# Attention scores: two half-array products side by side, or one full-array run with zero-padded keys

### What does this kernel compute?

```python
def gqa_block(q, k, v):          # 8 query heads, 2 key heads, head size 64
    s = jnp.einsum('bqkgd,bskd->bkgqs', q, k).astype(jnp.float32) * (HEAD_DIM ** -0.5)
    p = jax.nn.softmax(s, axis=-1).astype(v.dtype)
    return jnp.einsum('bkgqs,bskd->bqkgd', p, v)

def diff_block(q, k, v, lam):    # 4 heads, each with two queries and two keys of size 64
    s = jnp.einsum('bqhmd,bshmd->bhmqs', q, k).astype(jnp.float32) * (HEAD_DIM ** -0.5)
    p = jax.nn.softmax(s, axis=-1)
    p = p[:, :, 0] - lam * p[:, :, 1]
    return jnp.einsum('bhqs,bshe->bqhe', p.astype(v.dtype), v)
```

### What does the change do?

Keys are kept twice after they are turned: once with the first head's 64 partitions filled and zeros in the other 64 (`k_low`), once the other way round (`k_high`). ScalarE copies the low half out of PSUM and VectorE the high half, in place of one ScalarE copy of all 128 partitions; GpSimd writes the zeros during `project_attention`. A score product then takes all 128 partitions of the queries against `k_low` and then against `k_high`, in pieces of 384, 256, 256 and 384 columns, with no wait inside the step. Both heads now have the same order of keys, so the weighing of a "diff" step is one instruction in place of two. The context steps still use the halves. To make room, the modulation slabs of `project_attention` move and are loaded in two halves each, into memory in front of the old area that was the scratch of the software DMA queue, and the loads of small parameters move from that queue to SyncE's. `mod_groups` takes a slab as two halves; the products are the same.

```diff
...
@@ -180,8 +177,10 @@
         self.lr = at("lr", [P, T], x0 + 51200)
         self.g_t = [at(f"g_t{i}", [P, T], x0 + 53760 + 2560 * i) for i in range(3)]
         self.g_e = [at(f"g_e{i}", [P, T], x1 + 2560 * i) for i in range(2)]
-        self.gmod = [at(f"gmod{j}", [P, KT, W256], 8192 * j) for j in range(2)]
-        self.gmrow = at("gmrow", [P, W256], 16384)
+        front = -15360
+        self.gmod = [[at(f"gmod{j}{r}", [P, 4, W256], x) for r, x in enumerate(pair)]
+                     for j, pair in enumerate(((front, front + 4096), (front + 8192, x0 + 57344)))]
+        self.gmrow = at("gmrow", [P, W256], front + 12288)
         self.g_s = [at(f"g_s{u}", [P, NCH, P], 5120 * u) for u in range(4)]
         self.g_ker = at("g_ker", [P, 4, TT, P], x0 + 51200)
         self.g_am = at("g_am", [P, 2, 2, 2, P], x1 + 10240)
@@ -196,6 +195,10 @@
         self.rq = at("rq", [P, 8, TT, P], x1)
         self.glr = at("glr", [P, TT, BW], x1 + 20480)
         self.kv = at("kv", [P, 11, TT + 1, P], x0)
+        spare = [at(f"k{i}", [P, TT + 1, P], 3072 * i) for i in range(6)]
+        self.k_low = {"gqa": [self.kv[:, 8, :, :], self.kv[:, 10, :, :]], "diff": [x[:, :, :] for x in spare[2:6]]}
+        self.k_high = {"gqa": [spare[1][:, :, :], spare[0][:, :, :]],
+                       "diff": [at(f"k_high{j}", [P, TT + 1, P], front + 3072 * j)[:, :, :] for j in range(4)]}
         a = x0 + 33792
         self.r_sq = at("r_sq", [P, 2 * T], a)
         self.r_t = at("r_t", [P, 2 * T], a + 5120)
...
@@ -942,7 +946,9 @@
              4: [(3 + c, m.rq, 4 + c, TT, 0, 3) for c in range(2)],
              5: [(2 + 2 * c, m.rq, 6 + c, TT, 0, 4) for c in range(2)],
              6: [(c, m.kv, 8 + 2 * c, TT + 1, 1, 5) for c in range(2)],
-             8: [(c, m.kv, c, TT + 1, 2 + c // 2, 6 + c // 2) for c in range(4)]}
+             8: [(c, m.kv, c, TT + 1, 0, 6 + c // 2) for c in range(4)]}
+    k_of = [("gqa", 0, 1), ("gqa", 1, 0)] + [("diff", j, j) for j in range(4)]
+    first_k = sum(len(turns[s]) for s in (3, 4, 5))
 
     def consumed(s):
@@ -955,8 +961,9 @@
         def _(sp):
 
             def load_mod(j):
-                sp.dma_start(m.gmod[j % 2][:, :, :], k_tiles(d["w_mod"], L, mods[j] * W256, W256)
-                             ).then_inc(m.sem(f"mod_loaded{j % 2}"), 16)
+                w = by_halves(k_tiles(d["w_mod"], L, mods[j] * W256, W256))
+                for half in range(2):
+                    sp.dma_start(m.gmod[j % 2][half][:, :, :], w[half]).then_inc(m.sem(f"mod_loaded{j % 2}"), 16)
 
             load_mod(0)
             load_mod(1)
@@ -989,6 +996,22 @@
                 for j in range(2):
                     sp.wait_ge(m.sem(f"attention_mod{j}"), 16)
 
+        @block.gpsimd
+        def _(pool):
+            zeroed = m.sem("keys_zeroed")
+            for x in m.k_high["gqa"]:
+                pool.memset(x[0:HD, :, :], 0.0).then_inc(zeroed, 1)
+            for x in m.k_low["diff"]:
+                pool.memset(x[HD:P, :, :], 0.0).then_inc(zeroed, 1)
+            for j, x in enumerate(m.k_low["gqa"]):
+                pool.wait_ge(m.sem("turned"), first_k + j + 1)
+                pool.wait_ge(m.sem("k_stored0"), 16)
+                pool.memset(x[HD:P, :, :], 0.0).then_inc(zeroed, 1)
+            pool.wait_ge(m.sem("mod_used"), len(mods))
+            for x in m.k_high["diff"]:
+                pool.memset(x[0:HD, :, :], 0.0).then_inc(zeroed, 1)
+            pool.wait_ge(zeroed, 12)
+
         @block.scalar
         def _(act):
             def load_caches():
@@ -1054,10 +1077,15 @@
                             act.wait_ge(m.sem("turned"), turn + 1)
                             if stored:
                                 act.wait_ge(m.sem(f"k_stored{stored - 1}"), 16)
-                            nc.scalar.activation(buf[:, b, 0:tiles, :].rearrange("p t c -> p (t c)"),
-                                                 m.ps[:, 6:8, :].rearrange("p b c -> p (b c)")[:, 0:tiles * P], ACT.Copy,
-                                                 scale=(HD ** -0.5 if turn < 8 else 1.0)
-                                                 ).then_inc(m.sem("turned_copied"), 1)
+                            src = m.ps[:, 6:8, :].rearrange("p b c -> p (b c)")[:, 0:tiles * P]
+                            if turn < first_k:
+                                ins = nc.scalar.activation(buf[:, b, 0:tiles, :].rearrange("p t c -> p (t c)"), src, ACT.Copy,
+                                                           scale=HD ** -0.5)
+                            else:
+                                kind, j, _ = k_of[turn - first_k]
+                                ins = nc.scalar.activation(m.k_low[kind][j][0:HD, :, :].rearrange("p t c -> p (t c)"),
+                                                           src[0:HD, :], ACT.Copy)
+                            ins.then_inc(m.sem("turned_copied"), 1)
                             turn += 1
                 if s in units_at and slabs[s][2]:
                     act.wait_ge(m.sem("tile_copied"), 5 * group[s] + 5)
@@ -1125,6 +1153,12 @@
                     done = order.step(sum_mod(nc, m, 5, W256, 2, len(mods)))
                     dve.wait_ge(*done)
                     order.step(add_mod_bias(nc, m, L, 2 * mods[0], len(mods)))
+                for turn in {6: (8, 9), 8: (10, 11, 12, 13)}.get(s, ()):
+                    kind, _, j = k_of[turn - first_k]
+                    dve.wait_ge(m.sem("turned"), turn + 1)
+                    src = m.ps[:, 6:8, :].rearrange("p b c -> p (b c)")[HD:P, 0:(TT + 1) * P]
+                    nc.vector.tensor_copy(m.k_high[kind][j][HD:P, :, :].rearrange("p t c -> p (t c)"), src
+                                          ).then_inc(m.sem("high_copied"), 1)
                 for q in units_at.get(s, ()):
                     norm(q)
...
@@ -1165,15 +1199,18 @@
                                 pe.wait_ge(m.sem("caches"), 6 * 16)
                             if turn:
                                 pe.wait_ge(m.sem("turned_copied"), turn)
+                            if turn > first_k:
+                                pe.wait_ge(m.sem("high_copied"), turn - first_k)
                             for t in range(tiles):
-                                to = POS[t] if turn < 4 else t
+                                to = POS[t] if turn < 4 else t if turn < first_k else KEY_AT[t]
                                 last = nc.tensor.transpose(m.ps[:, 6 + to // 4, (to % 4) * P:(to % 4 + 1) * P],
                                                            buf[:, b, t, :], m.cst[:, K_ID:K_ID + P])
                             last.then_inc(m.sem("turned"), 1)
                             turn += 1
 
 
-KEYS = [[0, 1, 2, 3, TT], [TT, 0, 1, 2, 3]]
+KEYS = [0, 1, 2, 3, TT]
+KEY_AT = [0, 1, 2, 3, 5, 4]
 
 
 def attention(nc, m, d, L, nxt):
@@ -1247,7 +1284,7 @@
     def both(s):
 
         flat_set = score_set(s)
-        return bass.AP(flat_set.tensor, flat_set.offset, [list(flat_set.ap[0]), [896, 2], [1, T]])
+        return bass.AP(flat_set.tensor, flat_set.offset + P, [list(flat_set.ap[0]), [T, 2], [1, T]])
 
     def quad(s):
@@ -1292,28 +1329,22 @@
                     pe.wait_ge(m.sem("exp_done"), 2 * (s - 2) + 2)
                 low, high = slice(0, 64), slice(64, 128)
                 if qt < CTX:
-                    if kind == "gqa":
-                        qb, pos, kb = j, POS[qt], ((8, 10), (10, 8))[j // 2]
-                    else:
-                        qb, pos, kb = 4 + j, qt, (j, j)
-                    nc.tensor.matmul(m.ps[:, b + 1, 0:P], m.rq[low, qb, pos, :], m.kv[low, kb[0], TT, :],
-                                     start=True, stop=True).then_inc(m.sem("tail_scored"), 1)
-                    nc.tensor.matmul(m.ps[:, b + 2, :], m.rq[high, qb, pos, :],
-                                     m.kv[high, kb[1], 0:4, :].rearrange("p t c -> p (t c)"), start=True, stop=True)
-                    nc.tensor.matmul(m.ps[:, b, :], m.rq[low, qb, pos, :],
-                                     m.kv[low, kb[0], 0:4, :].rearrange("p t c -> p (t c)"), start=True, stop=True)
-                    pe.wait_ge(m.sem("tail_scored"), sum(x[1] < CTX for x in steps[:s + 1]))
-                    last = nc.tensor.matmul(m.ps[:, b + 1, 384:512], m.rq[high, qb, pos, :], m.kv[high, kb[1], TT, :],
-                                            start=True, stop=True)
+                    q = m.rq[:, j, POS[qt], :] if kind == "gqa" else m.rq[:, 4 + j, qt, :]
+                    k = j // 2 if kind == "gqa" else j
+                    for keys, first, n, to, at in ((m.k_low, 0, 3, b, P), (m.k_low, 3, 2, b + 1, 0),
+                                                   (m.k_high, 0, 2, b + 1, 2 * P), (m.k_high, 2, 3, b + 2, 0)):
+                        last = nc.tensor.matmul(m.ps[:, to, at:at + n * P], q,
+                                                keys[kind][k][:, first:first + n, :].rearrange("p t c -> p (t c)"),
```

(50 more changed lines are left out.)

### What did one profiled run look like?

How to read it: one execution, slowest core, us unless ns; L and a number is a source line. 1 busy time by engine, 2 the same in 40 slices (tenths; PEclk the granted TensorE clock), 3 DMA queues, 4 the chain that set the end, 5 groups by cost and what they waited for, 6 DMA issues and landing times. The chain is left out here.

```text
span 2386.1 us, 40526 instructions
## 1 busy us (share of the span) xinstructions
PE 2310.7 (97%) x16311; PEld 2139.7 (90%) x16311; DVE 1495.4 (63%) x2403; ACT 1065.7 (45%) x2121; POOL 194.7 (8%) x160
## 2 busy tenths in 40 slices
PE   7999999899999999999999999999999999999999
PEld 5877877799999999999997777778999999999998
DVE  5335568677664865747643565787676658467473
ACT  5433357644442642524346333674444345344252
POOL 1330000100003000000215200010000110000000
PEclk9999999999999999999999999999999999999999
DMA  9225440122225223232231163102222432323222
GB/s 299 96 68 172 143 152 28 45 80 80 75 94 159 63 79 88 81 98 68 93 125 53 51 199 120 33 1 71 80 80 80 159 81 73 105 62 98 65 73 84
DMA packets 246666, 224.01 MB, mean 94 GB/s; under 512 B 6945, under 2 KB 232305, under 8 KB 245969
## 3 DMA queue, kind: packets, MB, share of 16 engines
q1 hardware_dynamic: 242528, 219.25, 29.7%
q0 software_dynamic: 480, 0.66, 0.3%
q10 hardware_dynamic: 3472, 1.52, 0.2%
HBM read 211.70 MB, written 9.70 MB: 93 GB/s over the span
## 5 line engine op out<-in xcount | busy, mean ns | idle before, releaser
L2352 ACT ACTIVATE ring_high<-raw 128x512 fp32r<-128x512 f32 (+1 forms) x278 | 158.1, 609 | 250.0 <-PE ps L2706 150.4
L2492 DVE TENSOR_TENSOR ring_low<-raw,ring_high 128x512 fp32r<-128x512 f32 (+1 forms) x278 | 204.5, 761 | 69.3 <-ACT ring_high L2352 65.1
L2771 PE MATMUL ps<-hH,ring_low 128*128 128x320 f32 x640 | 197.9, 309 | 0.3
L2771 PE MATMUL ps<-hH,ring_high 128*128 128x320 f32 x640 | 197.8, 309 | 0.0
L2771 PE MATMUL ps<-hL,ring_high 128*128 128x320 f32 x640 | 197.8, 309 | 0.0
L1564 DVE SCALAR_TENSOR_TENSOR xT<-ps,mod,xT 128x512 f32<-128x512 f32 (+1 forms) x128 | 64.0, 545 | 193.4 <-PE ps L2706 193.4
L359 PE MATMUL ps<-wH,hL 128*128 128x512 f32 (+1 forms) x460 | 176.5, 384 | 5.2 <-DVE wL L871 2.6
L359 PE MATMUL ps<-wH,hH 128*128 128x512 f32 (+1 forms) x460 | 171.0, 372 | 0.0
L2706 PE MATMUL ps<-gH,ring_low 128*128 128x320 f32 x704 | 160.9, 310 | 0.3 <-DVE xT L1564 0.3
L2706 PE MATMUL ps<-gL,ring_high 128*128 128x320 f32 x704 | 160.4, 309 | 0.0
L2706 PE MATMUL ps<-gH,ring_high 128*128 128x320 f32 x704 | 160.3, 309 | 0.0
(11 more groups left out here) (384 smaller groups left out, 6194.8 us busy)
## 6 DMA issues: line engine op xcount, KB each, us to landing
raw<-in_w_in SPq DMA_DIRECT2D x56, 1024.0 KB, 5.4
raw<-in_w_ffn_in SPq DMA_DIRECT2D x88, 512.0 KB, 5.2
gmod<-in_w_mod SPq DMA_DIRECT2D x24, 1024.0 KB, 8.6
raw<-in_w_ffn_out SPq DMA_DIRECT2D x16, 1024.0 KB, 5.1
b_raw<-in_w_branch SPq DMA_DIRECT2D x22, 512.0 KB, 4.4
head_w<-in_w_mod SPq DMA_DIRECT2D x8, 1024.0 KB, 12.4
modw<-in_w_mod SPq DMA_DIRECT2D x8, 1024.0 KB, 7.6
raw<-in_w_out SPq DMA_DIRECT2D x8, 1024.0 KB, 5.8
```

The source lines that it names most:

```text
L2352: nc.scalar.activation(ring_block(m.ring_high, b, src.shape[1], src.shape[2]), src, ACT.Copy).then_inc(m.sem("w_high"), 1)
L2492: nc.vector.tensor_tensor(ring_block(m.ring_low, b, nk, cols), src, ring_block(m.ring_high, b, nk, cols).bitcast(F32), ALU.subtract).then_ ...
L2771: last = nc.tensor.matmul(m.ps[:, plan.banks[n, 0][BANK[what]], 0:HALF], w[:, k, :], a[:, k, :], start=(first and k == 0 and q == 0), stop ...
```

### What were the times without the change?

| | before |
|---|---|
| time, median of 3 runs | 2390.17 us (2383.72 to 2390.27) |
| the profiled execution's own time | 2387.86 us |
| its span in the trace | 2386.1 us |
| TensorE busy | 2310.7 us, 97% |
| VectorE busy | 1495.4 us, 63% |
| ScalarE busy | 1065.7 us, 45% |
| GpSimd busy | 194.7 us, 8% |
| mean granted TensorE clock | 0.992 of full speed |

### Did it help?

New time over old: 1.0171, so slower.

| | before | after |
|---|---|---|
| time, median | 2390.22 us (4 runs, 2383.72 to 2393.3) | 2430.69 us (4 runs, 2427.58 to 2432.23) |
| the profiled execution's own time | 2387.86 us | 2430.32 us |
| its span | 2386.1 us | 2428.5 us |
| TensorE busy | 2310.7 us | 2358.2 us |
| VectorE busy | 1495.4 us | 1501.9 us |

The ratio is 1.0171 (95% interval 1.0148 to 1.0195): the change makes the kernel 1.7% slower, by 40.5 us between the medians. The forecast was 2431 us.

The account below looks back on a forecast made before the run. The prediction took TensorE to bound the kernel's attention, with score columns passing one after the other. It summed 2390 + 48 - 8 + 1 = 2431 us, range 2413 to 2445.

Parts of the forecast that it names:

- TensorE sets the pace in attention: In attention TensorE is busy 78.77 of 80 us, so time added to a score product lengthens the stage.
- 48 - 8 = 40: Attention stages: +48 us from 64 score steps at +0.75 us each, less 8 us that fill existing TensorE waits.
- A step goes from 1.38 to 2.13 us: Attention score step on TensorE: 1280 columns, two passes, 0.83 ns per column, nothing beside them; +0.75 us in 64 steps.
- The strongest way to be wrong: Full-array score passes of 256 and 384 columns stream twice as fast: step 1.07 us, kernel 2370 us; chance of faster 0.04.
- Eight of the 48 us fill waits: TensorE in attention: 8 us taken back, from 6.0 us of waits for turned-weight copies and a little at stage ends.
- Second keys, zeroing and the moved loads: perhaps +1 us: Outside the scores: second copy of turned keys, their zeroing and the moved small loads add perhaps 1 us together.
- the gap of 0.10 us: Ahead of each old score step, after its four transposes: about 0.10 us lost, counted in the 1.38 us.

### Why was the prediction right?

The main cause of the added 40.5 us is the overlap lost on TensorE. Before, the scores of two heads ran at the same time on the two halves of the array's rows, and the 1280 columns of a step (128 queries of two heads), in two passes, took 1.28 us, with a gap of 0.10 us ahead. With all rows taken by one head's product and zeros under the other, the same columns pass one after the other: 2.15 us. The kernel before with only its score products widened to the whole array took 2433.13 us against 2388.92, and the changed kernel with only its scores put back on the halves took 2393.83 against 2430.69.

- **"TensorE sets the pace in attention"**: right. It was busy for 78.77 of 80 us before and 79.07 after, and the two attention stages grew by 22.4 and 18.5 us, 40.9 together, where the prediction had 48 - 8 = 40.
- **"A step goes from 1.38 to 2.13 us"**: right; the trace shows 2.15. The rate, 0.83 ns per column and pass taken from two sizes of pass, held for passes of 256 and 384 columns on 128 rows (0.84). The strongest way to be wrong, twice that rate on the whole array, did not happen. The Trainium skill, "TensorEngine Tiling (Array Packing)", section "Key Properties", says that tiles operate independently; the halves' passes that start between one another in these traces agree.
- **"Eight of the 48 us fill waits"**: the size is right, the reason only in part. 64 steps of 0.77 us are 49.3 us, and 40.9 arrived, so 8.4 did not. TensorE's idle time in the two stages fell by 4.6 us. The waits that the prediction named, for the copies of turned weights, gave 2.0 of that (from 6.0 to 4.0). Up to 1.7 us are the clock's, an estimate: the kernel before had 10 us at a mean granted clock of 0.83 in its second attention stage, and the changed kernel had no such stretch there. Where the rest went was not traced, so that 8 came out is partly luck.
- **"Second keys, zeroing and the moved loads: perhaps +1 us"**: not shown wrong, but two things in it were not foreseen. The start became 5.4 us shorter in the profiled pair, for the most part because small parameters no longer held up VectorE and the weight split behind it; moving those loads alone made the kernel before 3.7 us faster (2385.19 against 2388.92). The linear attention, merge and projections took 5.7 us longer. Of this only 1.9 us, in waits for VectorE's copy of the high keys, can be laid to the change: with the scores of the kernel before widened and nothing else touched, the same stages took 4.6 us longer as well. The gains and losses of the two parts alone, 44.2 - 3.7 us, come to the 40.5 measured, but that they meet so closely is at least partly chance: the changed kernel with its scores back on the halves was 4.9 us slower than the kernel before, although its loads were moved, and its score pieces of 256 and 384 columns, 0.10 us a step slower than the old ones, explain some 4 to 6 us of the 8.6 between.
- **What the wider product gives back** was in the sum only as the gap of 0.10 us. With all four products run on one half, one after the other, the kernel took 2458.17 us, the step 2.35 us, and the gap was again 0.10: going to a half and back costs about 0.29 us a step beside the whole array, some 18 us of the 27.5 above the changed kernel; in the execution that was profiled the rest went with a lower granted clock, whose cause is open. The halves side by side show the same gap, and still win, since their overlap is worth more. The same section of the Trainium skill states: "Mode switching requires drain"; the later start of half-array scores behind the transposes (0.20 us after the last of them, against 0.11 with the whole array) agrees, and the 0.29 us are this case's own number.

### What carries over to other kernels?

Padding a short contraction with zeros to fill the array does not make its columns pass faster: here columns set the time of a pass, not rows (0.83 ns per column on 64 rows, 0.84 on 128), so two half-height products side by side took 1.38 us with their gap, where one after the other on the whole array they took 2.15. Before such a change count the columns that pass one after the other, and read the cost per column from two sizes of pass already in the trace. When a change also moves loads or copies, price each as its own term: the moved loads alone were worth -3.7 us here, and the total hid it. And compare stages that nobody touched: between two traces they differed by 4.6 us, more than some of the terms at issue.

### What was not expected of the hardware?

Four half-array products in a row on the same 64 rows were slower (2.35 us and a gap of 0.10) than the same columns over the whole array (2.15, no gap). And a gap of 3.4 us in TensorE's work near the start, from late loads of small parameters, was followed by a stretch of 4 us at a mean granted clock of 0.60, a part of it at the lower level of 1.2 GHz, where pairs of passes started 0.53 us apart instead of 0.29: the wait cost more than its own length.
